# Output projections of two softmax attentions: the first two tiles are computed K-tile by K-tile inside the last steps of the attention

**Profile.** How to read it: one execution, slowest core, us unless ns; L and a number is a source line. 1 busy time by engine, 2 the same in 40 slices (tenths; PEclk the granted TensorE clock), 3 DMA queues, 4 the chain that set the end, 5 groups by cost and what they waited for, 6 DMA issues and landing times.

```text
span 1706.6 us, 32698 instructions
## 1 busy us (share of the span) xinstructions
PE 1606.4 (94%) x11872; PEld 1421.1 (83%) x11872; DVE 1308.7 (77%) x2229; ACT 869.5 (51%) x1505; POOL 104.3 (6%) x174
## 2 busy tenths in 40 slices
PE   6999899899999999788989999889999999899999
PEld 3778666688888888674789999789999998699999
DVE  5899897788767867678677787777887686578874
ACT  4664386343213433566555555355555586555542
POOL 0001030000000023120000212000000000000000
PEclk9999999999999999998999999999999999999999
DMA  9246651345667855340156667735555644055554
GB/s 368 89 137 224 218 149 51 123 144 184 202 193 238 263 173 169 112 140 12 53 186 202 217 208 263 316 102 176 179 183 177 205 153 158 13 164 183 182 196 137
DMA packets 80828, 292.02 MB, mean 171 GB/s; under 512 B 10432, under 2 KB 12224, under 8 KB 78928
## 3 DMA queue, kind: packets, MB, share of 16 engines
q1 hardware_dynamic: 69552, 249.03, 44.4%
q0 software_dynamic: 11168, 41.54, 7.6%
HBM read 270.54 MB, written 18.68 MB: 169 GB/s over the span
## 4 chain that ended last, share of the span: by engine, by line
PE 73%; DVE 18%; issue 4%; ACT 3%; DMA 2%; ACTq 0%; DVEq 0%; SPq 0%; POOLq 0%
PE bank L730 22%; PE bank L732 21%; PE bank L731 21%; DVE stat L2121 2%; DVE w_lo L1576 2%; DVE prob L2140 1%; PE bank L914 1%; DVE bank L1588 1%; DVE ada_raw L1589 1%; PE bank L925 1%; DMA raw<-weights 1%; PE bank L940 1%; DVE qk L1771 1%; DMA ada_raw<-ada_w 1%; PE bank L818 1%
## 5 line engine op out<-in xcount | busy, mean ns | idle before, releaser
L730 PE MATMUL bank<-u_hi,w_hi 128*128 128x256 f32 (+1 forms) x1936 | 615.9, 318 | 31.2 <-DVE u_lo L1951 19.2
L731 PE MATMUL bank<-u_lo,w_hi 128*128 128x256 f32 (+1 forms) x1936 | 600.8, 310 | 0.0
L732 PE MATMUL bank<-u_hi,w_lo 128*128 128x256 f32 (+1 forms) x1936 | 600.8, 310 | 0.0
L1576 DVE TENSOR_TENSOR w_lo<-raw,w_hi 128x1024 fp32r<-128x1024 f32 x372 | 452.2, 1222 | 143.9 <-ACT w_hi L1144 131.4
L1144 ACT ACTIVATE w_hi<-raw 128x1024 fp32r<-128x1024 f32 x360 | 375.4, 1049 | 172.8 <-PE bank L732 142.7
L730 PEld LDWEIGHTS bank<-u_hi,w_hi 128*128 128x128 f32 x1936 | 372.5, 192 | 59.6 <-issue 35.7
L731 PEld LDWEIGHTS bank<-u_lo,w_hi 128*128 128x128 f32 x1936 | 372.8, 193 | 22.3 <-issue 3.8
L732 PEld LDWEIGHTS bank<-u_hi,w_lo 128*128 128x128 f32 x1936 | 372.6, 192 | 18.4
L730 PE MATMUL bank<-hid_hi,w_hi 128*128 128x512 f32 (+1 forms) x512 | 174.0, 340 | 0.0
L732 PE MATMUL bank<-hid_hi,w_lo 128*128 128x512 f32 (+1 forms) x512 | 172.1, 336 | 0.0
L731 PE MATMUL bank<-hid_lo,w_hi 128*128 128x512 f32 (+1 forms) x512 | 172.0, 336 | 0.0
(11 more groups left out here) (317 smaller groups left out, 2260.3 us busy)
## 6 DMA issues: line engine op xcount, KB each, us to landing
raw<-weights SPq DMA_DIRECT2D x372, 512.0 KB, 3.4
ada_raw<-ada_w SPq DMA_DIRECT2D x80, 512.0 KB, 4.1
ada_first<-ada_w SPq DMA_DIRECT2D x16, 512.0 KB, 14.4
bias_sb<-bias_na POOLq DMA_DIRECT2D x16, 256.0 KB, 3.4
toep_dram<-zeros POOLq DMA_DIRECT2D x8, 512.0 KB, 9.1
bat_dram<-bat POOLq DMA_DIRECT2D x16, 256.0 KB, 4.2
ca_dram<-ca POOLq DMA_DIRECT2D x16, 256.0 KB, 3.8
s_bat<-bat_dram POOLq DMA_DIRECT2D x4, 1024.0 KB, 8.2
```

What stands on the lines that cost most here:

```text
L730: pe.matmul(dst, wh, hi[:, kt, xs], start=first, stop=False)
L731: pe.matmul(dst, wh, lo[:, kt, xs], start=False, stop=False)
L732: return pe.matmul(dst, wl, hi[:, kt, xs], start=False, stop=final)
L1576: TT(w_lo[:, slot, :], raw[:, slot, :], w_hi[:, slot, :].bitcast(F32), ALU.subtract).then_inc(S["lo"], 1)
```

**Starting point.**

- median of 3 runs: 1713.17 us (1711.31 to 1715.53)
- span of the profiled execution (its own time outside the profiler is not recorded): 1706.6 us
- TensorE busy: 1606.4 us, 94% of the span
- VectorE busy: 1308.7 us, 77%
- ScalarE busy: 869.5 us, 51%
- mean granted TensorE clock: 0.982
- attention of layer 0, 195 to 283 us: TensorE busy 80.66 of 88 us, VectorE 75.42
- wo0, 283 to 328 us: TensorE 43.81 of 45 us, VectorE 33.20
- attention of layer 1, 769 to 834 us: TensorE 55.20 of 65 us, VectorE 53.61
- wo1, 834 to 859 us: TensorE 23.29 of 25 us, VectorE 15.03

**Reference program.**

```python
y_lat = neighborhood_attention(ql, kl, vl, kc, vc, na_rpb) @ na_wo          # layer 0: wo0
y_ctx = context_attention(qc[:, :, :, None, :], kc, vc) @ na_wo
...
y_lat = sliding_window_attention(ql, kl, vl, kc, vc, sink) @ swa_wo         # layer 1: wo1
...
h_lat = h_lat + ga1 * y_lat                                                 # ga1, from c @ ada_w
h_lat = h_lat + ga2 * squared_relu_mlp(modulate(rms_norm(h_lat, g_mlp), sh2, sc2), w1, w2)
```

**Change tried.** The eight K-tiles of tiles 0 and 1 of wo0 and wo1 are computed in four portions of two K-tiles (12 matmuls each) by a new function `res_lead`, placed in the attention: two K-tiles before the transposes of the last group but one, two before the transposes of the last group, two before the values of the last group, and two after these. Each K-tile waits for its own att_l count, and the first portion for the exponentials of the last group but one, whose score banks (0 and 1) the two tiles take. The gemm of the stage then does tiles 2 and 3 and, written out instead of in a loop, tiles 4 to 7. The programs of ScalarE, VectorE and the queues are the same.

```diff
+            LED = {"wo0": 2, "wo1": 2}
...
+                elif name in LED:
+                    for jj in range(LED[name], body):
+                        gemm_tile(s, 0, jj, body)
+                    one(1)
...
+            def res_lead(name, kts, ready, at):
+
+                s = ST[name]
+                for kt in kts:
+                    pe.wait_ge(ready, at + kt + 1)
+                    for jj in range(LED[name]):
+                        if kt == 0:
+                            pe.wait_ge(S["lo"], CREDIT + s.unit0 + jj + 1)
+                        mm = products(s, jj, (s.unit0 + jj) % RING, kt, kt, kt == 0, kt == KT - 1)
+                        if kt == KT - 1:
+                            mm.then_inc(S["unit"], 1)
...
-            def attention(groups, base):
+            def attention(groups, base, name, at):
...
                     if n + 1 < n_g:
                         att_scores(groups, n + 1, base)
+                    if n == n_g - 1:
+                        pe.wait_ge(att_p, 2 * (base + n_g - 2) + 2)
+                        res_lead(name, (0, 1), att_l, at)
+                    if n == n_g:
+                        res_lead(name, (2, 3), att_l, at)
                     if 0 <= n - 1 < n_g:
                         att_transpose(groups, n - 1, base)
+                    if n == n_g + 1:
+                        res_lead(name, (4, 5), att_l, at)
                     if 0 <= n - 2 < n_g:
                         att_values(groups, n - 2, base)
+                res_lead(name, (6, 7), att_l, at)
...
-            attention(ATT0, 0)
-            pe.wait_ge(att_l, 16)
+            attention(ATT0, 0, "wo0", 8)
             gemm("wo0")
...
-            attention(ATT1, 32)
-            pe.wait_ge(att_l, 24)
+            attention(ATT1, 32, "wo1", 16)
             gemm("wo1"); row_total("wo1"); drained("wo1")
```

**Predicted.** TensorE looked like the limit of both output stages, with the VectorE and ScalarE chain almost as long. Last evictions +2.2 us in wo0 and -0.9 in wo1 summed to +1.3 us: 1714.4 us, range 1709.5 to 1719.

**Outcome.** Change in run time: +0.29%.

| | before | with the change |
|---|---|---|
| median, 11 runs each | 1711.76 us (1709.90 to 1715.53) | 1716.18 us (1712.52 to 1721.88) |
| ratio | | 1.0029, 95% interval 1.0020 to 1.0038: 0.0029 x 1711.76 = 5.0 us slower |
| span of the profiled execution | 1706.6 us (the runs of this kernel took about 2 us more than their span) | 1717.3 us (this run took 1719.48 us) |
| mean granted TensorE clock | 0.982 | 0.975 |

The two medians differ by 4.4 us, inside the 3.4 to 6.5 us of the interval. The first trace of before is one of its quick runs and the trace of after one of its slow ones, so the 10.7 us between the two spans are not the effect.

A forecast was written before the change was run, and what follows sets the result against it.

The forecast's parts named there:

- the chain of VectorE and ScalarE is almost as long as TensorE's work: In wo0 and wo1: TensorE looks like the limit, but ends chain waits only at 1.98 and 3.21 us in wo0.
- TensorE's gain would not reach the end: TensorE bubbles removed, 1.9 us in wo0 and 2.5 in wo1, would give 1708.8 us only if TensorE set the stages' end.
- the chain's slack: Waits ended by TensorE absorb part of the delay: 1.98 + 3.21 us in wo0, 1.66 + 1.87 in wo1.
- The delay of the last output and what is left of it at the last eviction: Last u_hi and u_lo 7.4 us later in wo0, 2.6 in wo1; last eviction 2.2 us later and 0.9 earlier.
- The row total and the norm behind each stage follow the last eviction: Behind wo0 and wo1: both shift with the last eviction, +2.2 and -0.9 us, no further term added.
- The strongest way to a loss: Late weight units or modulation rows: chain absorbs nothing, 7.4 + 2.6 us stay, 1723 us; chance of over 0.3% slower 0.13.

**Why the prediction was right in its direction and short in its size.**

The prediction forecast 1714.4 us, 1.3 us above the 1713.17 us known for the kernel before, and no change within 0.3%. Measured were 1716.18 us and a ratio of 1.0029 (1.0020 to 1.0038) to that kernel: inside the range, but a loss of about 5 us and not of 1.3. That it fell within 0.3% was partly luck, since the interval reaches beyond 1.003.

**The main cause.** The change takes waits from TensorE and puts its matmuls ahead of the output of the attention's last head pair. VectorE and ScalarE, which do a chain of split, modulation and eviction for each output tile behind that output, start later, and in wo0, the projection of layer 0, they end later: the last eviction came 2.29 us later. TensorE, done 1.3 us earlier, then waited 5.11 us instead of 1.57 before the row total (its short sum of squares for the norm) and ran it at a granted clock of 0.50 instead of 1.00: 3.78 us instead of 1.98. Together these are 4.1 us in wo0; wo1, the projection of layer 1, lost 0.25. With a weight split that stood behind the last output moved ahead of it, and TensorE's order kept, the ratio was 0.9995 (0.9984 to 1.0007): the loss is gone.

**That the chain of VectorE and ScalarE is almost as long as TensorE's work, and that TensorE's gain would not reach the end: right.** TensorE ended its products of wo0 1.3 us earlier (1.9 predicted) and those of wo1 2.7 us earlier (2.5 predicted). With one leading tile in each stage instead of two, the chain's slack took up the delay, and the kernel was 2.1 us faster than before (ratio 0.9988, 0.9976 to 1.0000).

**The delay of the last output and what is left of it at the last eviction: right.** Predicted was that the last output comes 7.4 us later in wo0 and 2.6 in wo1; measured were 7.9 and 2.6, taken from the attention's last scores. Predicted for the last evictions were +2.2 and -0.9 us, measured +2.29 and -0.64. The +2.29 is closer than its parts: the delay was 0.45 us larger than forecast, and the chain took up 5.56 us of it and not 1.98 + 3.21 = 5.19.

**The step that failed: "The row total and the norm behind each stage follow the last eviction", taken as a shift of an unchanged length.** The row total grew by 1.80 us in wo0 and by 0.89 in wo1, where TensorE's wait before it grew from 0.91 to 2.98 us. With these two terms the sum is 2.29 - 0.64 + 1.80 + 0.89 = 4.3 us; the timed ratio gives 5.0 (3.4 to 6.5). That the clock is a cause of its own is shown in a trace: with matmuls of constants put into the wait and the evictions as late as in the change, the row total of wo0 took 1.99 us. The timed ratio of that kernel, 1.0021 (1.0009 to 1.0034), is too wide to show the 2.3 us that the two stages gained by it. The Trainium skill says in "TensorE: Matmul & The Clock Gate", Part 1, that a gate halves TensorE's clock when it has been idle and restores it under work; by that rule the row total had to be priced at either clock, and the trace agrees: 1.98 us at 1.00, 3.78 us at 0.50.

**The strongest way to a loss, that the whole delay stays because weight units or modulation rows come late too: wrong.** In the traces of the change no wait of VectorE, ScalarE or TensorE in wo0 and wo1 is ended by a DMA, and 2.3 us of the 7.9 stayed.

**What stays open.** Leading in wo1 alone cost 4.6 us (ratio 1.0027, 1.0016 to 1.0038), though its stage lost 0.3 us; leading in wo0 alone cost 7.7 us (1.0045, 1.0030 to 1.0059), though its stage lost 4.0. Both lost the rest 200 us and more behind, in the state-space part between the stages down1b and glu, where nothing was edited and TensorE's granted clock was 0.84 to 0.89 instead of 0.93. So the effects of the two stages don't add up, and a part of any of these times may be made in that stretch. For the whole change it was 0.9 us there in both traces, or 2.6 us if one reads eight weight units further; how much of the timed 5 us that is, and what moves the clock there, is not shown.

**What to carry to other kernels.**

Filling an engine's wait helps only if what is put there does not stand ahead of the output that the next engine's chain starts with: add up the idle time that the filled engine ends in that chain ("<-PE" in the brackets) and lead no more than that. In wo0 that slack was 1.98 + 3.21 us: one tile, which delayed the output by 3.65 us, fitted and gained; two, which delayed it by 7.85 us, did not and lost. And where an engine finishes earlier while its successor finishes later, the wait between them grows from both sides: price TensorE's next short piece of work at half clock too.

**What the runs showed of the hardware.**

- The row total of wo0 was granted the full clock after waits of 1.24, 1.57 and 2.84 us (1.98 to 1.99 us long) and half the clock after 5.11 (3.78 us). In wo1, after 2.98 us, it was slower as well: 2.01 us instead of 1.12, most of it in the second group (1.20 us instead of 0.59).
- Executions of one kernel differ in where the clock falls. The second trace of the kernel before lost 1.2 us against its first at the start of up0a (granted clock 0.50 in the first 5 us there, 0.70 in the first trace) and 1.5 us in q1 (0.72 in 6 us where the first had 1.00), with the same order of work.
- A stretch of 76 us far behind the change, in which nothing was edited, took up to 82.8 us in kernels that differ from before only in TensorE's order in wo0 or wo1, and 80.7 in a second trace of one. TensorE's 980 matmul records there took 62.26 us at a mean granted clock of 0.93 and 67.81 us at 0.84.
